# Neighbourhood attention heads in column order with three key windows, one bias load a head, and another order of the first loads

### What is the reference?

```python
def neighbourhood_attention(q, k, v, rpb, meta_bias):      # q, k, v: (B, 16 + 256, 8, 128), normed
    ...
    s_mm = einsum('bqhd,bkhd->bhqk', qm, km) * scale + meta_bias   # meta queries see the meta keys only
    ...
    # a real query in column c sees all 4 rows of the 16 columns from clip(c - 8, 0, 48),
    # with a bias by row and column distance, and the 16 meta keys with meta_bias
    s_win = einsum('bjqhd,bijkhd->bjqhik', qr, kb) * scale + bias + col_mask
    s_met = einsum('bjqhd,bmhd->bjqhm', qr, km) * scale + mbias
    p = softmax(concatenate([s_met, s_win]))
    out = p_met @ vm + p_win @ vb
```

### Which lines change?

Queries and keys of the neighbourhood heads are written in column order (column c, then row r) where they are normed, and values where they are copied. The 16 meta keys stand at both ends of the keys, which makes 288. Tile 0 (86 queries) scores keys 0 to 128, tile 1 keys 0 to 216, tile 2 keys 128 to 288. Probabilities are transposed in key blocks of 128, 128 and 32, in five pieces where there were nine, and weighed in four matmuls of 172, 86, 86 and 86 columns where there were three of 258. The output goes back to grid order when it is copied out of PSUM. The bias of a head, laid out on the host in the shape of the tiles, comes in one DMA where there were seven.

At the start, the first piece of `h` comes as two halves, and the first weight chunk is split on ACT and DVE ahead of feature blocks 2 and 3. The weight chunks 2 and 3 are asked for once chunk 0 has landed, and chunks 4 to 6 as their slots come free, ahead of the constants.

```diff
+NA_KEYS = META + SEQ + META
+NA_WINDOWS = ((0, 128), (0, 216), (128, 288))
+NA_WIDE = 216
...
+        def by_column(ap):
+            return ap.rearrange("p (r c) -> p c r", r=ROWS)
+        def in_columns(ap):
+            return ap.rearrange("p (c r) -> p c r", r=ROWS)
+        def both_ends(ap):
+            return ap.rearrange("p (b m) -> p b m", m=META)[:, ::NA_KEYS // META - 1, :]
...
-            load_h(0)
+            load_h(0, 0, 2)
             load(0, 0)
+            load_h(0, 2, 2, h_half_landed)
             sp.wait_ge(h_landed[0], 16)
             load(1, 1)
             load_h(1)
+            sp.wait_ge(raw_landed[0], 16)
             load(2, 2)
+            load(3, 3)
             sp.wait_ge(h_landed[1], 16)
             load_h(2)
-            load(3, 3)
+            sp.wait_ge(lo_ready, 1)
+            load(4, 0)
+            sp.wait_ge(h_landed[2], 16)
             load_h(3)
+            sp.wait_ge(lo_ready, 2)
+            load(5, 1)
+            sp.wait_ge(lo_ready, 3)
+            load(6, 2)
             for dst, src in ((ones_s[:], ones), (ident_s[:], ident), (tab[:, 0:2, :], cos_sin)):
                 sp.dma_start(dst, src).then_inc(consts_landed, 16)
...
-                pool.dma_start(bias[0:QR, :, 0:META], bass.AP(meta_b.tensor, ...))
-                for r in range(ROWS):
-                    ...                        # six loads
+                pool.dma_start(bias[0:QR], na_bias[bass.ds(i, 1)].rearrange("h q t k -> (h q) t k"))\
                     .then_inc(bias_landed, 16)
...
             def na_normed(hd):
-                dve.scalar_tensor_tensor(qn_na[:, 0:NQ], qkv[:, hd, Q0:L], ...)
-                dve.scalar_tensor_tensor(kn_na[:], qkv[:, HEADS + hd, :], ...)
+                dve.scalar_tensor_tensor(qn_na[:, 0:2], q[:, Q0:META], gq, rq[:, Q0:META], ALU.mult, ALU.mult)
+                dve.scalar_tensor_tensor(in_columns(qn_na[:, 2:NQ]), by_column(q[:, META:L]), gq, by_column(rq[:, META:L]), ...)
+                dve.scalar_tensor_tensor(both_ends(kn_na[:]), twice(k[:, 0:META]), gk, twice(rk[:, 0:META]), ...)
+                dve.scalar_tensor_tensor(in_columns(kn_na[:, META:L]), by_column(k[:, META:L]), gk, by_column(rk[:, META:L]), ...)
...
                 for t in range(a.tiles):
-                    for kt, k, nk in a.kt:
+                    for kt, k, nk in a.kt_of[t]:
                         last = pe.transpose(aux[0:nk, kt, t * a.rows:(t + 1) * a.rows], a.sx[0:a.rows, t, k:k + nk], ...)
...
+                if a is NA:
+                    def product(kt, rows, q0, q1, start, stop):
+                        return pe.matmul(aux[:, 3, q0:q1], a.vt[0:rows, kt, :], a.pt[0:rows, kt, q0:q1], ...)
+                    product(0, P, 0, 2 * QR, True, False)
+                    product(1, NA_WINDOWS[1][1] - P, QR, 2 * QR, False, True)
+                    product(1, P, 2 * QR, NQ, True, False)
+                    product(2, NA_KEYS - 2 * P, 2 * QR, NQ, False, True).then_inc(a.s["pv"], 1)
...
             def na_scores(hd):
                 for t in range(QT):
-                    last = pe.matmul(aux[0:QR, t, 0:L], qn_na[:, t * QR:(t + 1) * QR], kn_na[:], ...)
+                    a, n = NA.starts[t], NA.spans[t]
+                    last = pe.matmul(aux[0:QR, t, 0:n], qn_na[:, t * QR:(t + 1) * QR], kn_na[:, a:a + n], ...)
```

More of the change, by code:

```diff
@@ L34 @@
 ROWS = SEQ // GRID
-RPR, RPW = 15, 2 * GRID - 1
+NA_KEYS = META + SEQ + META
+NA_WINDOWS = ((0, 128), (0, 216), (128, 288))
+NA_WIDE = 216
 ROPE = 64
@@ L103, in loads_of_slot, with build @@
     return at.i * (at.chunks // RING) + ((at.first.n + j) // RING + 1)
-def build(nc, hT, wts, vecs, ident, ones, tril, triu, cos_sin, rp, meta_b, relT, onehot,
+def build(nc, hT, wts, vecs, ident, ones, tril, triu, cos_sin, na_bias, relT, onehot,
           neg, inv_count, out):
@@ L173, in build @@
         qn_na = at("qn_na", 34816, [P, L])
-        kn_na = at("kn_na", 35904, [P, L])
-        vc_na = at("vc_na", 36992, [P, L])
+        kn_na = at("kn_na", 35904, [P, NA_KEYS])
+        vc_na = at("vc_na", 28736, [P, NA_KEYS])
         osq_na = at("osq_na", 38080, [P, NQ])
@@ L186, in build @@
         relT_s = at("relT_s", T0 + 6144, [BUCKETS, HEADS])
-        bias = at("bias", 26112, [P, 3, L])
+        bias = at("bias", 26112, [P, 3, NA_WIDE])
         bias2 = at("bias2", T0 + 4352, [P, 2, SEQ])
@@ L230, in build @@
         vec_landed, consts_landed, eps_ready = sem("vec_landed"), sem("consts_landed"), sem("eps_ready")
+        h_half_landed = sem("h_half_landed")
         h_landed = [sem(f"h_landed{q}") for q in range(4)]
@@ L259, in build, with __init__ @@
         class Att:
-            def __init__(self, kind, rows, tiles, keys, key_rows, scale, sx, pt, vt, osq, small, ss):
+            def __init__(self, kind, rows, tiles, keys, key_rows, scale, sx, pt, vt, osq, small, ss, windows=None):
                 self.sx, self.pt, self.vt, self.osq, self.small, self.ss = sx, pt, vt, osq, small, ss
@@ L265, in __init__ @@
                 self.nq = rows * tiles
-                self.kt = [(k // key_rows, k, min(key_rows, keys - k)) for k in range(0, keys, key_rows)]
+                windows = windows or [(0, (t + 1) * rows if kind == "moba" else keys) for t in range(tiles)]
+                last = max(end for _, end in windows)
+                self.kt = [(k // key_rows, k, min(key_rows, last - k)) for k in range(0, last, key_rows)]
                 self.s = S[kind]
-                self.spans = [(t + 1) * rows if kind == "moba" else keys for t in range(tiles)]
+                self.starts = [a for a, _ in windows]
+                self.spans = [b - a for a, b in windows]
+                self.kt_of = [[(kt, k - a, min(nk, b - k)) for kt, k, nk in self.kt if a <= k < b] for a, b in windows]
             def whole(self):
@@ L276, in parts @@
                     [(slice(t, t + 1), n) for t, n in enumerate(self.spans)]
-        NA = Att("na", QR, QT, L, KR, float(P) ** -0.5, sx_na, pt_na, vt_na, osq_na, small_na, ss_na)
+        NA = Att("na", QR, QT, L, P, float(P) ** -0.5, sx_na, pt_na, vt_na, osq_na, small_na, ss_na, NA_WINDOWS)
         MLA = Att("mla", QR, QT, L, KR, float(MLA_QK) ** -0.5, sx, pt, vt, osq, small, ss)
@@ L303, in build, with twice @@
         NCONST = 3 * 16
-        NA_DMAS = 7
+        NA_DMAS = 1
         MOBA_LOADS = 2 * (P // COPIES) * 16
+        def by_column(ap):
[4 more added lines that the diff above has]
+            return ap.rearrange("p (b m) -> p b m", m=META)[:, ::NA_KEYS // META - 1, :]
+        def twice(ap):
+            return ap.unsqueeze(1).to_broadcast([P, 2, META])
         def flat(ap):
@@ L320, in _, with load_h @@
             sp.dma_start(vec[:], vecs).then_inc(vec_landed, 16)
-            def load_h(q):
-                sp.dma_start(h[:, 4 * q:4 * q + 4, :], hT[:, 4 * q:4 * q + 4, :]).then_inc(h_landed[q], 16)
-            load_h(0)
+            def load_h(q, first=0, count=4, landed=None):
+                b = 4 * q + first
+                sp.dma_start(h[:, b:b + count, :], hT[:, b:b + count, :]).then_inc(landed or h_landed[q], 16)
+            load_h(0, 0, 2)
             load(0, 0)
+            load_h(0, 2, 2, h_half_landed)
             sp.wait_ge(h_landed[0], 16)
@@ L328, in _ @@
             load_h(1)
+            sp.wait_ge(raw_landed[0], 16)
             load(2, 2)
+            load(3, 3)
             sp.wait_ge(h_landed[1], 16)
             load_h(2)
-            load(3, 3)
+            sp.wait_ge(lo_ready, 1)
+            load(4, 0)
+            sp.wait_ge(h_landed[2], 16)
             load_h(3)
+            sp.wait_ge(lo_ready, 2)
+            load(5, 1)
+            sp.wait_ge(lo_ready, 3)
+            load(6, 2)
             for dst, src in ((ones_s[:], ones), (ident_s[:], ident), (tab[:, 0:2, :], cos_sin)):
                 sp.dma_start(dst, src).then_inc(consts_landed, 16)
-            with sp.Fori(1, NCH // RING) as i:
+            sp.wait_ge(lo_ready, 4)
+            load(7, 3)
+            with sp.Fori(2, NCH // RING) as i:
                 for s in range(RING):
@@ L360, in _ @@
             pool.wait_ge(chunk_used, AT_QKV.n)
-            pool.memset(bias[:], 0.0)
-            pool.drain()
-            pool.memset(bias[0:2, 0, META:L], NEG).then_inc(bias_free, 1)
+            pool.sem_inc(bias_free, 1)
             with pool.Fori(0, HEADS) as i:
                 pool.wait_ge(bias_free, i + 1)
-                pool.dma_start(bias[0:QR, :, 0:META], bass.AP(meta_b.tensor, i * META, [[0, QR], [0, 3], [1, META]]))\
+                pool.dma_start(bias[0:QR], na_bias[bass.ds(i, 1)].rearrange("h q t k -> (h q) t k"))\
                     .then_inc(bias_landed, 16)
-                for r in range(ROWS):
[L371 to L379, removed]
             pool.wait_ge(dist_stored, 16)
@@ L474, in copy_transposed @@
                 r = a.kt[0][2]
-                if a.whole():
+                if a is not MOBA:
```

(82 more changed lines are left out.)

### What does the profiler show before the change?

The page is one execution under the profiler, slowest core; times in us unless marked ns, Lnnn a source line. Parts: engine busy times, 40 slices in busy tenths (PEclk is TensorE's granted clock), DMA queues, the critical chain, the costliest instruction groups (busy, mean ns, idle before and its releaser), DMA issues.

```text
span 2800.1 us, 58228 instructions
## 1 busy us (share of the span) xinstructions
PE 2777.6 (99%) x22906; PEld 2745.0 (98%) x22906; DVE 1653.0 (59%) x2157; ACT 1244.9 (44%) x1532; POOL 121.5 (4%) x173
## 2 busy tenths in 40 slices
PE   9999999999999999999999999999999999999998
PEld 8898999999999999999999999999999999999998
DVE  7666786666666555454556665555655555554444
ACT  6455554344343444433444564444444334444343
POOL 0001200000000000000114200000000000000000
PEclk9999999999999999999999999999999999999999
DMA  7444455555555555555555445555555555555555
GB/s 236 140 128 118 126 162 196 180 180 180 188 180 187 194 182 174 195 192 178 182 176 166 163 162 187 187 189 189 183 186 186 183 186 180 180 184 197 183 173 181
DMA packets 141515, 498.34 MB, mean 178 GB/s; under 512 B 17688, under 2 KB 20120, under 8 KB 141392
## 3 DMA queue, kind: packets, MB, share of 16 engines
q1 hardware_dynamic: 136832, 491.34, 52.9%
q0 software_dynamic: 4560, 5.17, 1.3%
HBM read 493.76 MB, written 2.62 MB: 177 GB/s over the span
## 4 chain that ended last, share of the span: by engine, by line
PE 96%; DVE 1%; ACT 1%; DMA 1%; issue 0%; DVEq 0%; SPq 0%; ACTq 0%
PE acc L1257 31%; PE acc L1259 30%; PE acc L1258 30%; PE aux L1302 1%; DVE wlo L766 1%; PE aux L1292 0%; ACT whi L433 0%; PE aux L1386 0%; PE aux L1384 0%; DMA h<-in_hT 0%; PE aux L1378 0%; PE aux L1392 0%; DMA raw<-in_wts 0%; PE aux L1308 0%; PE aux L1398 0%
## 5 line engine op out<-in xcount | busy, mean ns | idle before, releaser
L766 DVE TENSOR_TENSOR wlo<-raw,whi 128x1024 fp32r<-128x1024 f32 x926 | 1121.4, 1229 | 815.0 <-ACT whi L433 810.6
L1257 PE MATMUL acc<-xh,whi 128*128 128x256 f32 (+3 forms) x4968 | 1411.3, 284 | 5.0 <-DVE xl L920 2.4
L1259 PE MATMUL acc<-xh,wlo 128*128 128x256 f32 (+3 forms) x4968 | 1399.7, 282 | 0.0
L1258 PE MATMUL acc<-xl,whi 128*128 128x256 f32 (+3 forms) x4968 | 1396.8, 281 | 0.0
L433 ACT ACTIVATE whi<-raw 128x1024 fp32r<-128x1024 f32 x926 | 958.4, 1056 | 871.4 <-PE acc L1259 841.4
L1257 PEld LDWEIGHTS acc<-xh,whi 128*128 128x128 f32 (+1 forms) x4968 | 938.1, 189 | 11.1 <-issue 5.3
L1258 PEld LDWEIGHTS acc<-xl,whi 128*128 128x128 f32 (+1 forms) x4968 | 935.5, 188 | 0.4
L1259 PEld LDWEIGHTS acc<-xh,wlo 128*128 128x128 f32 (+1 forms) x4968 | 935.4, 188 | 0.0
L1257 PE MATMUL acc<-acth,whi 128*128 128x256 f32 x1408 | 396.1, 281 | 0.4 <-DVE wlo L766 0.3
L1258 PE MATMUL acc<-actl,whi 128*128 128x256 f32 x1408 | 395.6, 281 | 0.0
L1259 PE MATMUL acc<-acth,wlo 128*128 128x256 f32 x1408 | 395.5, 281 | 0.0
(11 more groups left out here) (286 smaller groups left out, 2317.1 us busy)
## 6 DMA issues: line engine op xcount, KB each, us to landing
raw<-in_wts SPq DMA_DIRECT2D x928, 512.0 KB, 4.1
h<-in_hT SPq DMA_DIRECT2D x4, 544.0 KB, 4.6
bias<-distances POOLq DMA_DIRECT2D x64, 32.0 KB, 3.5
out_T<-h SPq DMA_DIRECT2D x4, 512.0 KB, 3.5
bias<-in_rp POOLq DMA_DIRECT2D x16, 64.0 KB, 5.2
distances<-quads POOLq DMA_DIRECT2D x1, 512.0 KB, 12.4
bias<-in_rp POOLq DMA_DIRECT2D x8, 44.0 KB, 4.7
bias<-in_rp POOLq DMA_DIRECT2D x8, 42.0 KB, 4.6
```

The lines of the kernel that those rows point to most:

```text
L766: dve.tensor_tensor(wlo[:, slot_of(at, j), :], raw[:, slot_of(at, j), :], whi[:, slot_of(at, j), :].bitcast(F32), ALU.subtract).then_inc(l ...
L1257: pe.matmul(dst, hi, x_hi(kt), start=kt == 0, stop=False)
L1258: pe.matmul(dst, hi, x_lo(kt), start=False, stop=False)
L1259: last = pe.matmul(dst, lo, x_hi(kt), start=False, stop=kt == chunks * per_chunk - 1)
```

### What were the times without the change?

| what | value |
|---|---|
| median of 3 runs | 2802.75 us (2802.05 to 2803.58) |
| the profiled execution | 2801.77 us |
| its span in the profile | 2800.1 us |
| TensorE matmul busy (PE) | 2777.6 us, 99% |
| VectorE busy (DVE) | 1653.0 us, 59% |
| ScalarE busy (ACT) | 1244.9 us, 44% |
| GpSimd busy (POOL) | 121.5 us, 4% |
| share of the last chain on PE | 96% |

### What was expected?

TensorE was taken to bound the kernel where the heads are computed. From 2802.75 us, 11 us came off for eight heads (1.4 us each) and 4 us for the start: 2787.75 us, predicted as 2788 us, range 2784 to 2792.

### What happened to the run time?

New time over old: 0.9966, so close to no change.

| | before | after |
|---|---|---|
| median of 7 runs each | 2803.1 us (2802.05 to 2803.99) | 2794.05 us (2792.94 to 2794.93) |
| ratio | 1 | 0.9966 (95% interval 0.9957 to 0.9976) |
| profiled execution, its span | 2801.77 us, 2800.1 us | 2792.94 us, 2791.3 us |

The kernel became 9 us faster. The forecast was 15 us, 2788 us, and 2784 to 2792 us as its range; the measured median lies 2 us above that range.

The account below looks back on a forecast made before the run.

Parts of the forecast that it names:

- TensorE bounds the heads: In the heads, TensorE has no idle time from 322 to 385 us; what leaves it there should come off the end.
- Scores, 0.52 us a head: Scores of each head go from 3 x 272 to 504 columns; 312 fewer at 1.67 ns make 0.52 us.
- Transposes, 0.3 us a head: In each head four of nine transposes go, starting some 0.075 us apart, worth 0.3 us.
- Weighing, 0.57 us a head by the column rate: Weighing in each head goes from 774 to 430 columns; 344 fewer at 1.67 ns make 0.57 us.
- 2 us named as a possible loss to weight loads: In the weighing, some 2 us of the heads' 11 us are lost if weight loads hold up the 86-column products.
- Added work on VectorE and ScalarE costs nothing: What the change adds on VectorE, ScalarE and the bias queue should not add to the kernel's end.
- The start, 4 us: At the start, 1 us from an earlier first matmul and 3 of 4 us of TensorE idle time and slow clock.
- the 1.4 us put down to the clock: At the start, TensorE runs 3 us at a granted clock of 0.53, which was said to cost 1.4 us more.

### Why the prediction missed the size

**The main cause of what was measured.** The kernel is bound by TensorE, and 9 us went off it: 5.9 us in the eight neighbourhood heads and 2.8 us at the start. With the old start put back and the new heads kept, the kernel took 2796.67 us against 2802.61 us on the same chip, 5.9 us less; the traces of before and after give 5.87 us for the stretch of the heads, from the first sums of squares of head 0 to the last token sum ahead of the second output projection. Inside it the scores gave 3.7 us and the transposes of probabilities 2.6 us, while the weighing of the values (the product of probabilities and values) gave only 0.9 us. The gain fell short of the forecast by 6 us: 5 us in the heads, 3.7 us of them in the weighing, and about 1.2 us at the start.

**TensorE bounds the heads: right.** It was said that what leaves TensorE there leaves the time. The stretch of the heads shrank by 5.87 us, and with the new heads alone the kernel took 5.9 us less.

**Scores, 0.52 us a head: right.** 312 columns at 1.67 ns gave 4.2 us over eight heads; measured 3.7 us.

**Transposes, 0.3 us a head: right.** Forecast 2.4 us, measured 2.6 us.

**Weighing, 0.57 us a head by the column rate: this is the step that failed.** It was costed as 344 columns at 1.67 ns, 4.6 us in all, with 2 us named as a possible loss to weight loads. Measured: 0.9 us. The change trades three products of 258 columns for four of 172, 86, 86 and 86, so two more records (an fp32 product stands in the trace as two; six become eight), and their time isn't that of their columns. Of the 3.7 us that were missing, the narrow last product explains 2.0 us and the weight loads most of the rest. The loads had been named as a risk but left out of the sum; nothing at all had been put down for the narrow product.

- The weight loads. A record over 128 rows and 86 columns takes 0.112 us instead of the 0.073 us of its columns (half of the 0.146 us that 172 columns take). With the three products widened to 128 columns the weighing of a head went only from 1.18 to 1.24 us, and in the trace its loads start 0.107 to 0.114 us apart at either width. The Trainium skill, page "TensorE: Matmul & The Clock Gate", section "LDWEIGHTS (loading the stationary operand)", gives the time of a load in ns as its columns divided by 1.2; an estimate of 107 ns for 128 columns follows from it. The loads of the weighing agree with it. The transposes of probabilities don't: with 128 loaded columns they stand 0.075 us apart, and there the measurement decides.
- The narrow product. The last one contracts over 32 rows, and going into it and out of it takes 0.2 us each where 128-row neighbours take 0.112 us. With it padded by zeros to 128 rows, the same columns and the same number of products took 0.93 us a head instead of 1.18 us, 2.0 us over eight heads, and the stretch of the heads 2.5 us less; the kernel took 2791.28 us against 2794.05 us, with intervals that overlap, so the size rests on the traces. So a part of the keys that is left out as work came back as a change of shape. The Trainium skill, page "TensorEngine Tiling (Array Packing)", section "Key Properties", says that changing the tiling mode drains TensorE. This trace agrees in that the distances into and out of the 32-row product are 0.09 us longer; that the product ran in a mode of its own is not shown by it. The latent heads' scores over 64 rows show such edges too, 0.32 us where 0.23 us is usual, and products over 86 to 91 rows show none.

**Added work on VectorE and ScalarE costs nothing: wrong by about 1 us.** The strided instructions grew from 0.48 to 0.71 us, and TensorE waited 1.3 us longer in the heads, before scores and behind the value transposes. With the stride taken out of the copies they went back to 0.48 us and the stretch of the heads shrank by 0.9 us. One 0.5 us wait, for an eviction of the projection, stayed, and its cause is open.

**The start, 4 us: too much by 1.2 us.** 1 us was forecast for an earlier first matmul and 3 us for the idle time and the half clock behind it. Between the traces of before and after the first matmul came 1.2 us earlier (8.91 to 7.67 us), the hole of 1.7 us and the half clock went. That it met the forecast of 1 us is in part luck: with the new order it started anywhere from 7.67 to 8.51 us in five executions, and with the old one at 8.91 and 8.50 us. And the forecast added the idle time and the loss by the clock as if nothing else stood behind them. VectorE did: TensorE now waits for it 0.6, 0.7 and 1.3 us. In the run with the new heads and the old start the clock stayed whole and TensorE still reached the first summing of squares at 46.59 us, against 46.50 us with the half clock, so the 1.4 us put down to the clock were worth nothing there. With three of four of VectorE's adds left out at the start, TensorE got there at 41.98 us instead of 43.66 us. The new order of loads is worth 2.8 us by the traces of before and after, 2.1 to 2.9 us over all executions, and the rest of the forecast lies behind VectorE.

### What carries over to other kernels?

Cost a product by the larger of its streaming and the load of the next weights, with both times taken from rows of the same kind of product: here an fp32 record with 128 loaded columns took 0.11 us whether 128 or 86 columns streamed, while a transpose with 128 loaded and 86 streamed took 0.075 us. Look for products over few rows between full ones: here a last piece of 32 rows was cheaper padded with zeros to 128 rows, as the zeros are written once. An idle hole or a slow clock on the bounding engine is worth only what the next engine in line leaves: add up that engine's work over the same stretch before counting the gain.

### What did the runs show of the hardware?

- Going from products of 128 rows to one of 32 and back costs 0.09 us at each edge, and the two records of the 32-row product stand 0.179 us apart instead of 0.112 us. Scores over 64 rows show an edge of 0.09 us as well; products over 86 to 91 rows show none.
- An fp32 product of 86 columns with 128 loaded columns takes 0.112 us a record, a transpose with the same widths 0.075 us; their weight loads last 180 to 193 ns and up to 143 ns.
- An fp32 VectorE instruction over 256 columns took 0.71 us where neighbouring elements of both its sources lay 64 apart, and 0.476 us where the elements followed each other.
- The same hole on TensorE (1.26 us busy in 3 us) was followed by 3 us at a granted clock of 0.53 in the trace of before, and by a clock of 1.00 in the run with the new heads and the old start.
